# One engine for all low halves: GpSimd's share of the weight splits goes to VectorE

**Profiler page.** One profiled execution on the slowest core, in us unless ns is written; L12 is line 12 of the kernel. 1 busy time (PEld: TensorE's weight loads), 2 busy tenths in 40 slices (PEclk: granted clock), 3 DMA queues, 4 the chain that ended last, 5 costly groups with the idle time before them and its releaser, 6 DMA issues.

```text
span 632.6 us, 11439 instructions; the slowest of 8 cores (623.0 to 632.6 us)
## 1 busy us (share of the span) xinstructions
PE 594.7 (94%) x4421; PEld 567.4 (90%) x4421; DVE 500.5 (79%) x842; ACT 363.4 (57%) x672; POOL 141.4 (22%) x74
## 2 busy tenths in 40 slices
PE   6998999999999798999999997979999999999996
PEld 6998987889997698999999997969999999999995
DVE  3797469845357976999987889895889899999873
ACT  4556737423334565666666675572466766666652
POOL 0000323211111711111113343331314111111232
PEclk8999988999999989899999999995899999999998
DMA  8551465311233577988879867654358677777861
GB/s 237 180 171 65 142 192 162 104 34 68 91 107 137 172 249 210 313 266 260 263 242 300 267 198 217 187 170 162 101 170 290 212 268 262 261 266 248 293 205 37
DMA packets 35173, 123.04 MB, mean 195 GB/s; under 512 B 4364, under 2 KB 5516, under 8 KB 35088
## 3 DMA queue, kind: packets, MB, share of 16 engines
q1 hardware_dynamic: 34680, 121.82, 59.8%
q10 hardware_dynamic: 440, 0.50, 0.3%
HBM read 120.53 MB, written 1.77 MB: 193 GB/s over the span
## 4 chain that ended last, share of the span: by engine, by line
PE 44%; DVE 39%; issue 7%; ACT 5%; DMA 3%; SPq 1%; ACTq 0%; DVEq 0%
DVE lo L1193 16%; PE bank L480 9%; PE bank L527 7%; PE bank L654 6%; DVE summed L1529 5%; PE bank L440 5%; ACT hi L874 4%; DVE summed L1221 4%; PE bank L481 4%; PE bank L443 3%; PE bank L676 2%; DVE full L1508 2%; DMA raw<-units 2%; DVE summed L1576 1%; DMA raw<-w_keys 1%
## 5 line engine op out<-in xcount | busy, mean ns | idle before, releaser
L1193 DVE TENSOR_TENSOR lo<-raw,hi 128x1024 fp32r<-128x1024 f32 x176 | 218.1, 1244 | 54.4 <-ACT hi L874 54.2
L874 ACT ACTIVATE hi<-raw 128x1024 fp32r<-128x1024 f32 x222 | 232.2, 1049 | 47.7 <-PE bank L481 34.3
L410 POOL TENSOR_TENSOR lo<-raw,hi 128x1024 fp32r<-128x1024 f32 x46 | 120.7, 2625 | 421.3 <-ACT hi L874 421.3
L440 PE MATMUL bank<-xs,hi 128*128 128x288 f32 x1072 | 177.3, 309 | 2.2 <-ACT hi L874 2.2
L440 PEld LDWEIGHTS bank<-xs,hi 128*128 128x128 f32 x1072 | 153.1, 196 | 3.5 <-issue 3.0
L443 PE MATMUL bank<-xs,lo 128*128 128x144 f32 x1072 | 141.7, 276 | 2.2 <-DVE lo L1193 1.1
L443 PEld LDWEIGHTS bank<-xs,lo 128*128 128x128 f32 x1072 | 137.4, 197 | 4.8 <-DVE lo L1193 3.4
L480 PE MATMUL bank<-hid,hi 128*128 128x288 f32 x352 | 86.8, 341 | 3.4 <-DVE hid L1538 1.8
L481 PE MATMUL bank<-hid,lo 128*128 128x144 f32 x352 | 80.8, 229 | 0.0
L480 PEld LDWEIGHTS bank<-hid,hi 128*128 128x128 f32 x352 | 66.2, 188 | 4.5 <-DVE hid L1538 2.5
L481 PEld LDWEIGHTS bank<-hid,lo 128*128 128x128 f32 x352 | 67.3, 191 | 0.0
(11 more groups left out here) (254 smaller groups left out, 837.9 us busy)
## 6 DMA issues: line engine op xcount, KB each, us to landing
raw<-units SPq DMA_DIRECT2D x208, 512.0 KB, 4.7
raw<-prior_t SPq DMA_DIRECT2D x7, 512.0 KB, 8.3
raw<-prior_x SPq DMA_DIRECT2D x7, 512.0 KB, 4.0
raw<-w_keys SPq DMA_DIRECT2D x4, 520.0 KB, 9.8
xT<-own SPq DMA_DIRECT2D x1, 576.0 KB, 12.9
c_smp<-state_in SPq DMA_DIRECT2D x1, 514.0 KB, 12.6
c_prompt<-c_own SPq DMA_DIRECT2D x1, 514.0 KB
c_sample<-c_smp SPq DMA_DIRECT2D x1, 514.0 KB
```

Of the source, the lines that this page charges most:

```text
L410: nc.gpsimd.tensor_tensor(lo[:, slot, :, :], raw_piece(n_lo - N_WK), hi[:, slot, :, :].bitcast(F32), ALU.subtract).then_inc(lo_pool, 1)
L440: pe.matmul(bank[b][:, 0:TOK2], hi[:, m % SPLIT, k, :], both(x, k), start=(k == 0), stop=False)
L874: act.activation(hi[:, m % SPLIT, :, :], raw_piece(m), ACT.Copy).then_inc(hi_ok, 1)
L1193: dve.tensor_tensor(lo[:, m % SPLIT, :, :], raw_piece(m), hi[:, m % SPLIT, :, :].bitcast(F32), ALU.subtract)\
```

**Starting point.**

- time, median of 3: 636.66 us
- profiled execution, span: 632.6 us (cores 623.0 to 632.6)
- PE busy: 594.7 us (94%)
- DVE busy: 500.5 us (79%), 842 instructions
- ACT busy: 363.4 us (57%)
- POOL busy: 141.4 us (22%), 74 instructions
- L410 POOL, 46 subtractions: 120.7 us, mean 2625 ns
- L1193 DVE, 176 subtractions: 218.1 us, mean 1244 ns
- L1529 DVE, 44 products with `rinv`, 128x288: 39.2 us, mean 892 ns
- L1576 DVE, 32 products with `rinv`, 128x144: 27.8 us, mean 872 ns
- L1508 DVE, 32 products with the gains, 128x144: 19.0 us, mean 593 ns
- HBM read: 120.53 MB, 193 GB/s over the span

**Reference program.**

```python
for i in range(DEPTH):                       # DEPTH = 2
    xn = rmsnorm(x, g_mix[i])
    if i % 2 == 0: y, (C, n, m) = mlstm_mixer(xn, state, a_w_in, a_b_gate, a_g_out, a_w_out)
    else:          y, v = chunk_mlp_mixer(xn, b_w_in, b_g_v, b_w_s, b_b_s, b_w_out)
    x = x + y
    x = x + swiglu(rmsnorm(x, g_ffn[i]), f_w_gu[i], f_w_down[i])   # (silu(g) * up) @ w_down
y = rmsnorm(x, g_final)                      # D_MODEL 1024, D_FF 2816, MLP_INNER 2048
```

**Patch.** The selection `by_pool` goes, and with it POOL's loop over units. VectorE subtracts every unit, in order; every wait for a low half is on `lo_dve`. POOL keeps the additions of the sums of squares (L423).

```diff
--- before.py
+++ after.py
@@ -119,19 +119,9 @@
     return 1 + i
 
 
-def by_pool(i):
-
-    m = i - N_WK
-    if M_AOUT <= m < M_GU0 + 4:
-        return i % 2 == 1
-    if M_Q <= m < M_AOUT or M_BV + 4 <= m < M_BOUT:
-        return i % 8 in (1, 4, 7)
-    return m >= M_GU0 and i % 8 == 1
-
-
 def lo_count(i):
 
-    return sum(by_pool(j) == by_pool(i) for j in range(i + 1))
+    return i + 1
 
 
 def last_in_bank(p):
@@ -274,7 +264,7 @@
         own_loaded, const_loaded, rowc_loaded, state_loaded = (
             sem(x) for x in ("own_loaded", "const_loaded", "rowc_loaded", "state_loaded"))
         loaded = [sem(f"loaded{r}") for r in range(RAW)]
-        hi_ok, lo_dve, lo_pool = sem("hi_ok"), sem("lo_dve"), sem("lo_pool")
+        hi_ok, lo_dve = sem("hi_ok"), sem("lo_dve")
         used = sem("used")
         mix_loaded, stored = sem("mix_loaded"), sem("stored")
         consts_ok = sem("consts_ok")
@@ -331,7 +321,7 @@
 
         def is_split(i):
 
-            return (lo_pool if by_pool(i) else lo_dve), lo_count(i)
+            return lo_dve, lo_count(i)
 
         def over(ap, n):
 
@@ -397,24 +387,10 @@
 
         @block.gpsimd
         def _(pool):
-            n_lo = 0
             n_acc = 0
-
-            def ahead(m):
-
-                nonlocal n_lo
-                while n_lo <= load_of(min(m + AHEAD, N_PIECE - 1)):
-                    if by_pool(n_lo):
-                        slot = (n_lo - N_WK) % SPLIT
-                        pool.wait_ge(hi_ok, n_lo + 1)
-                        nc.gpsimd.tensor_tensor(lo[:, slot, :, :], raw_piece(n_lo - N_WK), hi[:, slot, :, :].bitcast(F32),
-                                                ALU.subtract).then_inc(lo_pool, 1)
-                    n_lo += 1
-
 
             for stage, (m0, nk) in enumerate(PROJECTIONS):
                 for o in range(2, KD):
-                    ahead(m0 + units_to(o, nk) - 1)
                     pool.wait_ge(squared, 1 + KD * stage + o)
                     if o == 2:
                         pool.wait_ge(ssq_mm, stage + 1)
@@ -423,7 +399,6 @@
                     nc.gpsimd.tensor_tensor(acc[:, :], sq[:, 0, :] if o == 2 else acc[:, :], sq[:, o - 1, :], ALU.add)\
                         .then_inc(acc_ok, 1)
                     n_acc += 1
-            ahead(N_PIECE)
 
 
         @block.tensor
@@ -1178,8 +1153,6 @@
 
             def rest(i):
 
-                if by_pool(i):
-                    return
                 dve.wait_ge(hi_ok, i + 1)
                 if 1 <= i <= N_WK:
                     for k in range(KD // N_WK):
```

**Effect.** The kernel now needs 4.2% less time.

The kernel takes 609.62 us instead of 635.67 us (medians); the ratio is 0.958, with a 95% interval of 0.953 to 0.964. That is 26 us, against 8 us forecast.

A forecast was written before the change was run, and what follows sets the result against it. TensorE, busy 594.7 of 632.6 us, could give only idle time and clock; VectorE set the pace in places. Gains of 5, 2 and 1 us: 636.7 - 8 = 628.5 us (as written), range 619 to 638 us.

The forecast's parts named there:

- that reading: VectorE's multiplication by rinv at 376.75 us took 2.17 us, ending with a POOL subtraction: VectorE held up while POOL works.
- The rival: Not in the prediction, no chance given: gain from low halves ready sooner, POOL's taking 2.6 us against 1.2 us.
- the price of a held unit: Products with rinv: at least 1.5 us lost per POOL unit, against 1.24 us for subtracting it on VectorE.
- 0.4 us of net gain: In 366 to 466 us, where VectorE sets the pace: 12 units x 0.4 = 5 us.
- the clock: TensorE's granted clock falls to 0.76 in the second half of 366 to 466 us; its recovery a bonus, not counted.
- TensorE's idle time: Both feed-forward layers: 2 us of TensorE's idle time to gain; idle only 2.1 us in 276 to 353 us.
- 1 us for the projections: Projections: 1 us gain, from multiplications by the gains with a 296 ns median and a 593 ns mean.
- The fear that did not come true: VectorE alone becomes the bound; a third of 57 us on the path, about 650 us; slower by over 1% 0.08.

**Why the prediction had the right direction and a third of the size.**

**The main cause: while POOL subtracts, VectorE's instructions with both inputs in SBUF, or with one and a scalar, wait for it to end.** Taking POOL's 46 subtractions of 128x1024 away cut VectorE's other work from 282.4 to 211.4 us, and the kernel went from 635.67 to 609.62 us. With 46 subtractions put back on POOL whose result nobody uses, the kernel took 652.97 us; with 138 memsets in their place, POOL busy for even longer, 616.46 us. The prediction had read this holding from one multiplication of 2.17 us that ended with a POOL subtraction; that reading held, and what failed were the terms worked out from it. The Trainium skill's page "SBUF — State Buffer", section "🔬 SBUF: two separate sides", calls the ports that VectorE and GpSimd share "an exclusive lock, not a bandwidth split", taken by a VectorE instruction in a two-port mode or, only against a GpSimd instruction that reads SBUF, by one with two SBUF inputs. The runs agree: subtractions on VectorE took 1226 ns in the mean with the memsets and up to 2929 ns with POOL's unused subtractions.

**The rival, that POOL's low halves merely came late** (2625 ns each against 1244 ns on VectorE), falls with the run of the 46 unused subtractions: in it all low halves came from VectorE, and at 652.97 us it was the slowest of all kernels. In the trace of the kernel before TensorE waited for one of POOL's low halves once, for 0.9 us.

**The step that failed first: the price of a held unit.** The prediction took 1.5 us lost per POOL unit, from the delays of the products with `rinv` alone, against 1.24 us for the subtraction on VectorE, and put 0.4 us of net gain on each of 12 units in the chunk MLP's inputs, 5 us. The two prices leave 0.26 us; the 0.4 us had no row behind it, the 1.5 us being called a lower bound. But POOL holds whichever instruction comes next, not only products. Over the two input projections (the v half and the u half) up to the mixing VectorE's busy time fell from 47.21 to 39.77 us with 8 subtractions more: 2.15 us lost per unit, a net 0.93 us. VectorE set the pace there (39.77 of 41.80 us busy in the changed kernel), and its delay also came back to it, since ScalarE, in order, waits for VectorE's product before it makes the next high half: these waits of ScalarE fell from 16.0 to 6.6 us, and VectorE's for high halves from 2.9 to 1.3 us. The stretch fell from 50.8 to 41.8 us, 7.4 us of it VectorE's busy time and 1.6 us its idle time. With POOL's subtractions put back in these projections alone the kernel took 623.95 us, 14.3 us for 12 units, where 5 us had been forecast. By the medians of the eight cores the change gave 9.1 us in this stretch and 4.9 us in the stage with the mixing behind it, where the rest of the 12 units lies.

**The second: the clock was left out.** The prediction called it a bonus and counted nothing. In the stage with the mixing (the rest of the u half and the products with `mixw`), TensorE is busy throughout, and its time follows the granted clock. In the kernel before the clock fell to 0.5, the lower of its two levels (1.2 GHz), on all eight cores, for 3.4 to 23.9 us, and the stage took 27.0 to 36.0 us. In the changed kernel it fell on three cores: the stage takes 25.5 us on five, 27.1 us on two and still 34.6 us on one. Where the clock is equal, so is the time, with POOL's subtractions or without, so the median's 4.9 us are the clock's. Rows of the u half ahead of this stage and of the stage itself (from and to in us, length, then busy time of PE, PEld, DVE, ACT, POOL, clock, DMA share, GB/s): in the kernel before both on core 7 and the stage on core 2, in the changed one both on core 1 and the stage on cores 3 and 0.

```profile
404.60:423.60 19.00, 14.74 (x116) 13.88 (x113) 17.91 (x26) 12.48 (x25) 8.12 (x3) 1.00 0.61 178
423.60:459.60 36.00, 35.97 (x176) 32.80 (x176) 26.77 (x49) 14.44 (x34) 7.14 (x3) 0.67 0.39 129
...
426.60:453.60 27.00, 27.00 (x177) 24.62 (x177) 26.14 (x48) 14.69 (x33) 7.11 (x3) 0.94 0.56 176
```

```profile
387.40:402.50 15.10, 14.29 (x116) 13.88 (x114) 14.82 (x28) 12.96 (x26) 0.00 (x0) 1.00 0.71 213
402.50:437.10 34.60, 34.59 (x177) 31.53 (x177) 25.30 (x55) 14.57 (x34) 0.00 (x0) 0.70 0.46 149
...
406.50:433.60 27.10, 27.09 (x177) 24.72 (x177) 25.32 (x55) 14.51 (x34) 0.00 (x0) 0.94 0.58 189
...
404.50:430.00 25.50, 25.50 (x177) 23.12 (x177) 24.85 (x55) 14.62 (x33) 0.00 (x0) 1.00 0.63 199
```

Ahead of this stage TensorE had been kept waiting in the kernel before: it was busy for 14.8 of the 18.9 to 19.7 us of the u half on every core, and for 14.3 of 15.1 us in the changed kernel. With POOL's subtractions put back in these projections alone the clock fell again on all eight cores, and the stage took 28.2 to 36.0 us. Why it still falls on three cores of the changed kernel and not on the other five, whose u half reads the same, stays open. The time is that of the slowest core, and one core is still caught, so the metric gets less than the median does.

**The third: TensorE's idle time is no cap.** For both feed-forward layers the prediction allowed 2 us, as TensorE was idle for only 2.1 us of 77. Layer 1 alone gave 4.3 us: 5.2 us in gate and up, of which 0.9 us came back in the stage behind, as the cut between the two is an instruction of VectorE that used to come late. TensorE's idle time in gate and up fell by 2.0 us (96.60 - 93.93 against 91.40 - 90.75). Another part lay inside its busy time: matmuls that follow one another with small waits are drawn as busy. Starts show it. A unit starts 1.95 us after the one in front of it; in the kernel before, each time after a POOL subtraction, two units took about 2.05 and 2.28 us (up to the starts at 529.98 and 532.26, and at 546.01 and 548.29 us), and eight took 16.06 us instead of 15.63 us. From the first to the last of the 44 units it is 87.2 us before and 85.4 us after, 1.8 us, of which idle time is 0.6 us (same columns):

```profile
490.80:578.00 87.20, 85.94 (x694) 84.70 (x693) 81.51 (x142) 60.66 (x128) 13.41 (x7) 1.00 0.74 256
```

```profile
468.20:553.60 85.40, 84.75 (x695) 84.58 (x694) 81.47 (x153) 64.29 (x130) 1.56 (x1) 1.00 0.82 269
```

Over the whole span, 27.0 us shorter, TensorE's idle time fell by 17.9 us and its busy time by 9.1 us, from 594.7 to 585.6 us. With POOL's subtractions put back in both feed-forward layers and the chunk MLP's output projection alone the kernel took 616.84 us, 7.2 us for 18 units.

**What the prediction did not look at.** The first 204.4 us, down to the first product with the gains, gave 4.2 us, though VectorE is busy for only 131 of 204 us there (core 7 of the kernel before); the prediction's 1 us for the projections came from the products with the gains, which start only behind it, in stages that gave 2.1 us (up to the first low half of `hid`) and 2.5 us (down projections of layer 0). The gate and up projections of layer 0, inside the 2 us for both layers, gave 0.3 us (75.8 and 75.5 us). On core 1 of the changed kernel the DMA share from 225 to 268 us is 1.00 at 293 GB/s, and on core 0 ScalarE waits up to 6.9 us for a unit to land, so the likely reason is that the load of the weights sets the pace; this was only read from the trace, not tried.

**The fear that did not come true**: VectorE, alone with all 222 subtractions, would become the bound (650 us). VectorE had been losing 71.0 us to POOL, more than the 53.1 us that the subtractions added. (The forecast's last line has a slip without weight: 636.7 - 8 is 628.7 us, not 628.5.)

**What to carry to other kernels.**

Before work goes to GpSimd, count what it takes from VectorE: up to the duration of the GpSimd instruction where VectorE has two SBUF operands to work on, not zero. Here it was 1.5 us on average and 2.15 us where VectorE sets the pace, for a subtraction that VectorE does in 1.23 us. The sign in a profile is a VectorE line whose mean is far over its median (872 against 309 ns) while its PSUM additions stay at 0.30 us, and the test is a decoy on GpSimd, an instruction of the same kind on a buffer of its own that nobody waits for. Read a gain on TensorE from the distance between the starts of equal matmuls, not from its idle time.

**What the runs showed of the hardware.**

- A POOL instruction that only writes still holds some of VectorE's: those with one SBUF input and a scalar (with 138 memsets on POOL 372 instead of 295 ns in the mean for 128x144, 2084 instead of 1347 ns for 128x2048), but not those with two SBUF inputs (458 and 1226 ns as without). The Trainium skill's page "SBUF — State Buffer", section "Who interferes with whom", says both: a VectorE instruction with two SBUF inputs contends with a GpSimd one that reads, "not with one that only writes it", and `tensor_scalar` can enter a two-port mode that contends.
- The holding goes both ways. In the kernel before a POOL subtraction begun at 389.70 us took 3.62 us, while VectorE's of 389.92 us took its usual 1.20 us. In the changed kernel POOL's additions of 128x144 take 0.49 us at the least and 1.05 us or more where a VectorE subtraction is under way: the one begun at 206.91 us ended 0.34 us after VectorE's of 206.40 to 207.62 us. In the mean they went from 837 to 1095 ns.
- Additions with one input in PSUM were never held: 281 to 308 ns over all 120 in the kernel before, 298 ns in the mean with 46 unused subtractions on POOL.
- A float32 subtraction of 128x1024 on POOL took 2227 ns in the mean (median 1969) in place, on a buffer of its own, and 2625 ns (median 2446) from `raw` and `hi`.
